# Attention by pairs: the inverse sums written 64 times side by side and transposed once for both heads

## The chip, the cores and the metric

One Trainium2 chip, one core of it. The metric is the device time of one execution in microseconds (us). TensorE (PE in the profile) multiplies, with its weight loads shown apart as PEld; VectorE is DVE, ScalarE is ACT, GpSimd is POOL, and SyncE (SP) issues most transfers.

## What is computed

The program runs two transformer blocks in a row. The change is in the attention layer of the first one: 512 latent rows, 16 query heads of 64 in 4 groups, 768 keys (512 latent and 256 context).

```python
def attend(q_blk, k, v):
    s = jnp.einsum('bqkgd,bskd->bkgqs', q_blk, k, preferred_element_type=jnp.float32) * scale
    p = jax.nn.softmax(s, axis=-1).astype(v.dtype)
    return jnp.einsum('bkgqs,bskd->bqkgd', p, v)
```

The rest (a state space layer, two mixtures of experts, and a second block with a recurrence, two more attentions and a feed-forward layer) is the same in both kernels.

## The kernel before

The program is a row of stages, each with a block of code per engine; a stage begins when the one before has ended on all engines. `attend_pairs` is one such stage. Its work is cut into 32 units: 8 pairs of heads by 4 blocks of 128 query rows. A unit holds both heads of a pair, so its scores are 128 rows by 2 x 768 columns of fp32, three banks of PSUM; units alternate between two sets of three banks.

For unit n, by name:

- **scores(n)**, TensorE, line 3179: 18 products into the unit's three banks. It may start when the banks are free, which is when the turned probabilities of unit n-2 have all been copied out of them (`copied(n - 2)`, two semaphores, one for ScalarE's copies and one for VectorE's).
- **maxima(n)**, VectorE, lines 3258 and 3261: the row maxima of both heads, then the shift for the exponential.
- **exponentials(n)**, ScalarE, line 3231: two exponentials of 128x768, which also leave the row sums, one number per row and head, in `row_stats`.
- **turn(n)**, TensorE, line 3191: 12 transposes of 128x128, back into the unit's banks.
- **copy_turned(n)**: three copies of 128x512 to SBUF. For even n ScalarE makes one (line 3238) and VectorE two (line 3272); for odd n ScalarE two and VectorE one.
- **invert(n)**, VectorE, line 3266: the inverse of the two sums of each row, 128x2.
- **output(n)**, TensorE, line 3206: 12 products with the values, which leave the transposed outputs of one head on partitions 0 to 63 and of the other on 64 to 127. Behind them, line 3210, two products per unit bring the inverse sums into the same layout: a column of inverses broadcast to 64 columns, times the identity.
- **scale_out** (VectorE, lines 3279 and 3281), **leave** (ScalarE line 3243, VectorE line 3287), once for two units: outputs times inverses, then split into a high and a low part.

Each engine's order is written out by hand. TensorE: scores(n+1), turn(n), output(n-1). VectorE: maxima(n+1), invert(n), copy_turned(n), then scale_out or leave. So VectorE's copies out of the banks of unit n come behind invert(n), and scores(n+2) waits for those copies. The `identity` that names the products of lines 3191 and 3210 is `env.ident`.

Of the kernel before, what the change touches and what calls it, by code (L numbers as in the profile page):

```python
# [15 lines left out]
P = 128  # L16
# [11 lines left out]
HD = 64  # L28
# [3080 lines left out]
def attend_pairs(env, base, pairs, keys, scale, qT, q_parts, kT, k_parts):  # L3109
# [5 lines left out]
    ps = env.ps  # L3115
    kt = keys // P
    n_units = NL * len(pairs)
    with Stage(env, base) as st:
        prob = st.sb("probabilities", [P, 2, 2 * keys])
        pT = st.sb("probabilities_turned", [P, 2, 2 * keys])  # L3120
        whole = st.sb("outputs", [P, 2, 2 * P])
        stat = st.sb("row_stats", [P, 8, 4])
        middle, score, shift, exped = st.sem("shared_bank_half"), st.sem("scores"), st.sem("shifts_ready"), st.sem("exponentials")
        inverse, turned = st.sem("inverses_ready"), st.sem("banks_turned")
        pT_a, pT_v = st.sem("turned_copied_by_act"), st.sem("turned_copied_by_dve")
        outs, scaled, high, left = st.sem("outputs"), st.sem("outputs_scaled"), st.sem("outputs_high"), st.sem("outputs_left")
# [3 lines left out]
        def spot(n, a, b):  # L3130

            return flat(ps[:, 3 * (n % 2):3 * (n % 2) + 3, :])[:, a:b]

        head = lambda r: slice(r * keys, (r + 1) * keys)
        one = lambda n, r, i: stat[:, 2 * (n % 4) + r, i:i + 1]
        by_act = lambda n: 1 + n % 2

        def copied(n):

            acts = sum(by_act(m) for m in range(n + 1))  # L3140
            return (pT_a, acts), (pT_v, 3 * (n + 1) - acts)

        @block.sync
        def _(sp):
            env.ring_.load_to(sp, len(env.ring_.ends) + SLOTS)
# [14 lines left out]
        @block.tensor  # L3160
        def _(pe):
            def scores(n):
                qs, ks = pairs[n // NL][0:2]
                i = slice(n % NL * P, (n % NL + 1) * P)
                if n % NL == 0 and n:
                    pe.wait_ge(queries, n // NL)
                if n % (2 * NL) == 0 and n:
                    pe.wait_ge(keys_, n // (2 * NL))
                if n >= 2:
                    for sem, count in copied(n - 2):  # L3170
                        pe.wait_ge(sem, count)
                w = keys // 3
                for c in ((2, 2), (0, 1), (1, 0)):
                    for m, (x, y) in enumerate(((0, 0), (0, 1), (1, 0))):
                        for r in range(2):
                            a = c[r] * w
                            if (c[r], r, m) == (0, 1, 0):
                                pe.wait_ge(middle, n + 1)
                            mm = pe.matmul(spot(n, r * keys + a, r * keys + a + w), qs[r][x][:, i], ks[r][y][:, a:a + w],
                                           start=m == 0, stop=m == 2, skip_group_check=True)  # L3180
                            if (c[r], r, m) == (2, 0, 2):
                                mm.then_inc(middle, 1)
                mm.then_inc(score, 1)

            def turn(n):
                for t in range(2 * kt):
                    if t == 0:
                        pe.wait_ge(exped, 2 * n + 1)
                    if t == 4:
                        pe.wait_ge(exped, 2 * n + 2)  # L3190
                    tr = pe.transpose(spot(n, t * P, (t + 1) * P), prob[:, n % 2, t * P:(t + 1) * P], env.ident[:])
                    if t % 4 == 3:
                        tr.then_inc(turned, 1)

            def output(n):
                vs, m = pairs[n // NL][2], n // 2
                if n % 2 == 0 and m >= 2:
                    pe.wait_ge(scaled, m - 1)
                for sem, count in copied(n):
                    pe.wait_ge(sem, count)  # L3200
                a = n % 2 * P
                rows = [slice(r * HD, (r + 1) * HD) for r in range(2)]
                for t in range(kt):
                    for r in range(2):
                        b = r * keys + t * P
                        pe.matmul(ps[rows[r], 6 + m % 2, a:a + P], vs[t], pT[:, n % 2, b:b + P], start=t == 0, stop=t == kt - 1,
                                  skip_group_check=True)
                pe.wait_ge(inverse, n + 1)
                for r in range(2):
                    mm = pe.matmul(ps[rows[r], 6 + m % 2, 2 * P + a:3 * P + a], one(n, r, 3).broadcast_to([P, HD]), env.ident[:],  # L3210
                                   start=True, stop=True, skip_group_check=True)
                if n % 2 == 1:
                    mm.then_inc(outs, 1)

            scores(0)
            for n in range(n_units):
                if n + 1 < n_units:
                    scores(n + 1)
                turn(n)
                if n >= 1:  # L3220
                    output(n - 1)
            output(n_units - 1)

        @block.scalar
# [29 lines left out]
        @block.vector  # L3254
        def _(dve):
            def maxima(n):
                dve.wait_ge(score, n + 1)
                dve.tensor_reduce(stat[:, 2 * (n % 4):2 * (n % 4) + 2, 0], spot(n, 0, 2 * keys).rearrange("p (r k) -> p r k", r=2),
                                  AX.X, ALU.max)
                dve.drain()  # L3260
                dve.tensor_scalar(stat[:, 2 * (n % 4):2 * (n % 4) + 2, 1], stat[:, 2 * (n % 4):2 * (n % 4) + 2, 0], -scale, None,
                                  ALU.mult).then_inc(shift, 1)

            def invert(n):
                dve.wait_ge(exped, 2 * n + 2)
                dve.reciprocal(stat[:, 2 * (n % 4):2 * (n % 4) + 2, 3], stat[:, 2 * (n % 4):2 * (n % 4) + 2, 2]).then_inc(inverse, 1)

            def copy_turned(n):
                for b in range(by_act(n), 3):
                    s = slice(b * HALF, (b + 1) * HALF)  # L3270
                    dve.wait_ge(turned, 3 * n + b + 1)
                    dve.tensor_copy(pT[:, n % 2, s], spot(n, s.start, s.stop)).then_inc(pT_v, 1)

            def scale_out(m):
                dve.wait_ge(outs, m + 1)
                if m >= 2:
                    dve.wait_ge(high, m - 1)
                b = ps[:, 6 + m % 2, :]
                dve.tensor_copy(whole[:, m % 2, :], b[:, 2 * P:4 * P])
                dve.drain()  # L3280
                dve.tensor_tensor(whole[:, m % 2, :], b[:, 0:2 * P], whole[:, m % 2, :], ALU.mult).then_inc(scaled, 1)

            def leave(m):
                dve.wait_ge(high, m + 1)
                p, a = m // 2, m % 2 * 2 * P
                hi, lo = (x[:, a:a + 2 * P] for x in pairs[p][3])
                dve.tensor_tensor(lo, whole[:, m % 2, :], hi, ALU.subtract).then_inc(left, 1)

            maxima(0)
            for n in range(n_units):  # L3290
                if n + 1 < n_units:
                    maxima(n + 1)
                invert(n)
                copy_turned(n)
                if n % 2 == 0 and n >= 2:
                    scale_out(n // 2 - 1)
                if n % 2 == 1 and n >= 3:
                    leave(n // 2 - 1)
            scale_out(n_units // 2 - 1)
            leave(n_units // 2 - 1)  # L3300
# [796 lines left out]
def build(nc, ins, out):  # L4097
# [20 lines left out]
    with ExitStack() as es:  # L4118
# [117 lines left out]
        for p in range(QH // 2):  # L4236
            g = 2 * p // (QH // KVH)
            vs = [kv[:, t_, KVH * HD + g * HD:KVH * HD + (g + 1) * HD] for t_ in range(NT)]
            pairs.append(([tuple(x[b, p, :] for x in halved["q"]) for b in halves_],
                          [tuple(x[b, g, :] for x in halved["k"]) for b in halves_], vs, tuple(x[:, p, :] for x in oT)))  # L4240
        attend_pairs(env, AREA - 3 * SLOT + QH // 2 * LAT, pairs, TOK, HD ** -0.5, whole["q"], halved["q"], whole["k"], halved["k"])
        stream = expert_stream(env, 1)
        project_add(env, 2 * NL * D, X, oT, KD, gate=env.mod_dram[1, 0, 2 * D:3 * D], ahead=lambda sp: stream.load_to(sp, SLOTS + 2))
# [115 lines left out]
```

## Time and profile before

| | |
|---|---|
| three runs | 3414.39, 3420.81, 3420.27 us, median 3420.27 |
| span of the profiled execution | 3415.6 us |
| TensorE busy | 3074.9 us, 90% of the span |
| VectorE busy | 1344.1 us, 39% |
| ScalarE busy | 992.2 us, 29% |
| GpSimd busy | 848.0 us, 25% |
| this stage (first product of line 3179 to the last instruction of line 3287) | 1660.3 to 1819.1 us |

The profiled execution has no time listed beside its span; the span lies within the three runs, 4.7 us below their median. Busy shares are of the whole span, over stages with different limits; the stage of the change is 4.6% of it.

### The profile page before, as it was taken

The numbers are of one execution on the slowest core, as the hardware profiler recorded it, in microseconds if no ns is written. First come the engines' busy times: TensorE is split into PE (matmuls) and PEld (weight loads), VectorE is DVE, ScalarE is ACT, GpSimd is POOL, SyncE is SP. The second block draws the span as 40 slices with busy tenths as digits, with TensorE's granted clock in tenths as the row PEclk, the third lists the DMA queues.
The fourth block names the chain that finished last, engine by engine and source line by source line (L and its number), as shares of the span: only waits on it lengthen the run. The fifth ranks groups of instructions, "written<-read, shape, count | busy, mean of one in ns | idle before, by whom it ended". The sixth has DMA issues, their size and how long they took to land. (4 is left out here: it accounts for less than half of the span.)

```text
span 3415.6 us, 41560 instructions
## 1 busy us (share of the span) xinstructions
PE 3074.9 (90%) x16557; PEld 1975.1 (58%) x16557; DVE 1344.1 (39%) x2157; ACT 992.2 (29%) x2252; POOL 848.0 (25%) x599
## 2 busy tenths in 40 slices
PE   5999997889969999979899698887998999889998
PEld 2778885667723333327687233332776646668877
DVE  1118876775321111115774221212626853433321
ACT  3112124664122121224463111111333331432211
POOL 4333333760000101022301000000432203334443
PEclk9999999999979999999999899999999999999999
DMA  5444454533199999973304999999123224132130
GB/s 216 160 165 136 154 188 155 167 105 141 45 385 401 394 403 384 403 286 138 112 2 178 356 402 410 404 412 363 56 90 108 71 105 148 50 130 99 68 138 36
DMA packets 272046, 697.22 MB, mean 204 GB/s; under 512 B 16017, under 2 KB 62957, under 8 KB 269549
## 3 DMA queue, kind: packets, MB, share of 16 engines
q1 hardware_dynamic: 263072, 672.32, 52.2%
q0 software_dynamic: 6656, 16.78, 2.0%
q10 hardware_dynamic: 2124, 5.46, 0.4%
q8 instruction: 132, 2.16, 0.3%
q14 instruction: 62, 0.50, 0.0%
HBM read 647.30 MB, written 47.22 MB: 203 GB/s over the span
## 5 line engine op out<-in xcount | busy, mean ns | idle before, releaser
L728 PE MATMUL ps<-h_parts,weights_high 128*128 128x512 f32 (+3 forms) x2560 | 743.7, 376 | 26.8 <-PEq L261 13.6
L134 POOL TENSOR_TENSOR weights_low<-ring,weights_high 128x1024 fp32r<-128x1024 f32 (+1 forms) x205 | 499.6, 2441 | 679.2 <-ACT weights_high L127 669.4
L728 PEld LDWEIGHTS ps<-h_parts,weights_high 128*128 128x128 f32 (+2 forms) x2560 | 465.0, 189 | 132.0 <-issue 26.9
L728 PE MATMUL ps<-h_parts,weights_low 128*128 128x512 f32 (+2 forms) x1280 | 478.2, 374 | 0.0
L2370 PE MATMUL ps<-area 128*32 128x512 f32 (+1 forms) x1632 | 286.3, 598 | 2.6 <-ACT area L2458 2.5
L728 PEld LDWEIGHTS ps<-h_parts,weights_low 128*128 128x128 f32 (+1 forms) x1280 | 241.9, 189 | 46.5 <-issue 0.6
L127 ACT ACTIVATE weights_high<-ring 128x1024 fp32r<-128x1024 f32 x137 | 142.8, 1053 | 250.2 <-PE ps L728 217.1
L2568 PE MATMUL ps<-area 128*64 128x512 f32 x832 | 190.0, 609 | 20.7 <-ACT area L2648 7.0
L728 PE MATMUL ps<-weights_high,h_parts 128*128 128x512 f32 x608 | 196.8, 399 | 0.0
L2370 PEld LDWEIGHTS ps<-area 128*32 128x32 f32 (+1 forms) x1632 | 84.1, 124 | 189.4 <-issue 186.6
L1192 DVE SCALAR_TENSOR_TENSOR area<-area,param_columns 128x772 f32<-128x772 f32 x128 | 182.2, 1424 | 10.3 <-issue 0.9
L2370 PE MATMUL ps<-ring,area 128*32 128x512 f32 (+1 forms) x864 | 155.4, 595 | 0.1
L2568 PEld LDWEIGHTS ps<-area 128*64 128x64 f32 x832 | 69.5, 140 | 132.6 <-issue 131.0
L2356 POOL DMA_INDIRECT summed_rows<-area,picked_half_rows x16 | 25.1, 1568 | 483.6 <-DVE area L2495 483.6
L728 PEld LDWEIGHTS ps<-weights_high,h_parts 128*128 128x128 f32 x608 | 115.1, 189 | 34.1 <-issue 7.5
L728 PE MATMUL ps<-weights_high,y_parts 128*128 128x512 f32 x384 | 126.7, 402 | 0.0
L2568 PE MATMUL ps<-ring,area 128*64 128x512 f32 x432 | 104.1, 629 | 20.0 <-DMA ring<-in_moe_w 6.8
L728 PE MATMUL ps<-weights_low,h_parts 128*128 128x512 f32 x304 | 120.4, 396 | 0.0
L2557 POOL DMA_INDIRECT area<-normed_rows,picked_rows x16 | 15.7, 981 | 396.8 <-PE ps L2574 367.1
L728 PE MATMUL ps<-weights_high,hidden_parts 128*128 128x512 f32 x352 | 111.7, 398 | 2.3 <-PEq L261 2.3
L128 POOL CAST weights_high<-ring 128x1024 fp32r<-128x1024 f32 (+1 forms) x49 | 50.7, 1035 | 252.5 <-PE ps L728 252.3
L1381 ACT ACTIVATE weight_parts<-ps,area 128x128 f32<-128x128 f32 x384 | 104.5, 387 | 29.2 <-PE ps L1307 29.0
(525 smaller groups left out, 4830.2 us busy)
## 6 DMA issues: line engine op xcount, KB each, us to landing
area<-in_moe_w SPq DMA_DIRECT2D x103, 2048.0 KB, 24.7
ring<-in_moe_w SPq DMA_DIRECT2D x54, 2048.0 KB, 26.0
weight_parts<-in_moe_w SPq DMA_DIRECT2D x35, 2048.0 KB, 24.8
ring<-in_ada_w SPq DMA_DIRECT2D x24, 2048.0 KB, 8.8
ring<-in_ssd_in_w SPq DMA_DIRECT2D x12, 2048.0 KB, 8.1
ring<-in_w_in SPq DMA_DIRECT2D x11, 2048.0 KB, 7.8
ring<-in_w_ffn_in SPq DMA_DIRECT2D x10, 2048.0 KB, 7.9
area<-x_dram SPq DMA_DIRECT2D x12, 1024.0 KB, 5.0
```

The source lines that it names most:

```text
L127: return eng.activation(hi, src, ACT.Copy)
L128: return eng.tensor_copy(hi, src)
L134: pool.tensor_tensor(lo, views[k][:, ks, cols], hi, ALU.subtract).then_inc(self.low_p, 1)
L728: mm = pe.matmul(out, a, b, start=start and n == 0, stop=stop and n == 2)
L1192: last = dve.scalar_tensor_tensor(c, pad[:, f % 2, j:j + width], col(env, "ssd_conv_w", j * 32 + f), c, ALU.mult, ALU.add)
L1381: last = act.activation(ex[:, u % 3, d, h * P:(h + 1) * P], spread_at(u, d)[:, h * P:(h + 1) * P], ACT.Exp, bias=nacum[:, c, hh:hh + 1])
L2356: pool.indirect_dma_start(out=halves, out_offset=at(env.spots, e), in_=y[e % 2], in_offset=None, compute_op=ALU.add).then_inc(added, 16)
L2370: mm = pe.matmul(ps[i * n:(i + 1) * n, bank, :], x, w, start=first, stop=last, skip_group_check=True)
L2557: pool.indirect_dma_start(out=rows_in[e % 2], out_offset=None, in_=env.xn_dram[layer], in_offset=where).then_inc(gathered[e % 2], 16)
L2568: mm = pe.matmul(ps[i * L:(i + 1) * L, bank, :], x, w, start=first, stop=last, skip_group_check=True)
```

## The change

Two instructions of each unit are replaced, and a tile of 4 x 128 columns is added. The reciprocal on VectorE now writes its two inverses 64 times each, side by side, from a broadcast read of the sums; one transpose of that 128x128 tile then gives TensorE's result for both heads, in place of the two products of line 3210. On TensorE each of those products is two passes, so a unit loses four instructions in the trace and gains one.

```diff
-        stat = st.sb("row_stats", [P, 8, 4])
+        stat, wide = st.sb("row_stats", [P, 8, 4]), st.sb("inverses_by_dim", [P, 4, P])
...
                 pe.wait_ge(inverse, n + 1)
-                for r in range(2):
-                    mm = pe.matmul(ps[rows[r], 6 + m % 2, 2 * P + a:3 * P + a], one(n, r, 3).broadcast_to([P, HD]), env.ident[:],
-                                   start=True, stop=True, skip_group_check=True)
+                tr = pe.transpose(ps[:, 6 + m % 2, 2 * P + a:3 * P + a], wide[:, n % 4, :], env.ident[:])
                 if n % 2 == 1:
-                    mm.then_inc(outs, 1)
+                    tr.then_inc(outs, 1)
...
             def invert(n):
                 dve.wait_ge(exped, 2 * n + 2)
-                dve.reciprocal(stat[:, 2 * (n % 4):2 * (n % 4) + 2, 3], stat[:, 2 * (n % 4):2 * (n % 4) + 2, 2]).then_inc(inverse, 1)
+                dve.reciprocal(wide[:, n % 4, :].rearrange("p (r d) -> p r d", r=2),
+                               stat[:, 2 * (n % 4):2 * (n % 4) + 2, 2:3].broadcast_to([P, 2, HD])).then_inc(inverse, 1)
```

On VectorE, in the middle of the stage, an even and an odd unit of before (`bank0_1` is the semaphore of the scores, `bank0_3` of the exponentials, `bank0_5` of the transposes, `bank0_8` of the outputs):

```order
L3258 TENSOR_REDUCE area<-ps 128x2 [waits bank0_1]
L3261 TENSOR_SCALAR area<-area 128x2
L3266 RECIPROCAL area<-area 128x2 [waits bank0_3]
L3272 COPY area<-ps 128x512 [waits bank0_5] x2
L3279 COPY area<-ps 128x256 [waits bank0_8]
L3281 TENSOR_TENSOR area<-ps,area 128x256
```

The same place with the change, where line numbers are two lower up to the reciprocal and one lower behind it:

```order
L3256 TENSOR_REDUCE area<-ps 128x2 [waits bank0_1]
L3259 TENSOR_SCALAR area<-area 128x2
L3264 RECIPROCAL area<-area 128x128 [waits bank0_3]
L3271 COPY area<-ps 128x512 [waits bank0_5] x2
L3278 COPY area<-ps 128x256 [waits bank0_8]
L3280 TENSOR_TENSOR area<-ps,area 128x256
```

Nothing moved on VectorE: the reciprocal keeps its place between the shift and the copies, with 128 elements a row where it had 2.

On TensorE at the end of a unit, before (`area` holds the turned probabilities, the values and the statistics; the rows of line 3179 are the first products of the next scores, `bank0_4` is the semaphore of the inverses, `bank0_6` and `bank0_7` those of the copies):

```order
L3206 MATMUL ps<-area 64x128 x11
L3210 MATMUL ps<-identity,area 64x128 [waits bank0_4]
L3210 MATMUL ps<-identity,area 64x128
L3179 MATMUL ps<-k_high_12170,q_high_12168 128x256 [waits bank0_7,bank0_6]
```

The same place with the change:

```order
L3206 MATMUL ps<-area 64x128 x11
L3209 MATMUL ps<-identity,area 128x128 [waits bank0_4]
L3179 MATMUL ps<-k_high_12170,q_high_12168 128x256 [waits bank0_7,bank0_6]
```

Here two products of 64 rows became one transpose of 128; the waits and all other rows are the same, and ScalarE, GpSimd and SyncE issue what they did.

## Rows read from the trace of the kernel before

**Rows 1.** Busy us by engine, then granted clock, DMA share and GB/s, mid-stage.

```profile
1740.00:1780.00 40.00, 38.76 (x510) 34.36 (x506) 30.32 (x53) 25.53 (x53) 0.00 (x0) 1.00 0.01 2
```

**Rows 2.** Waits in the stage: us in total, times, longest us.

```profile
DVE area L3258 <- PE ps L3179: 35.3, 31, 2.5
...
PE ps L3179 <- DVE area L3272: 7.2, 17, 0.9
```

**Rows 3.** Timeline of TensorE mid-stage: start, us; "<-" behind an idle time its releaser.

```profile
1702.14 0.39 PE L3179 MATMUL ps<-k_high,q_high 64*128 64x256 f32 x2 [0.30 <-DVE area L3272]
...
1703.40 1.53 PE L3191 MATMUL ps<-identity,area 128*128 128x128 f32 x12
1704.86 1.53 PE L3206 MATMUL ps<-area 128*64 128x128 f32 x24
1706.22 0.39 PE L3210 MATMUL ps<-identity,area 128*64 128x128 f32 x4
1706.54 0.39 PE L3179 MATMUL ps<-k_high,q_high 64*128 64x256 f32 x2
...
1711.31 0.39 PE L3179 MATMUL ps<-k_high,q_high 64*128 64x256 f32 x2 [0.31 <-DVE area L3272]
```

**Rows 4.** Timeline of VectorE over the same stretch.

```profile
1703.51 1.76 DVE L3258 TENSOR_REDUCE area<-ps 128x2 f32<-128x1536 f32 x1 [0.68 <-PE ps L3179]
...
1705.42 0.16 DVE L3266 RECIPROCAL area<-area 128x2 f32<-128x2 f32 x1
1705.49 0.67 DVE L3272 COPY area<-ps 128x512 f32<-128x512 f32 x1
...
1707.90 1.76 DVE L3258 TENSOR_REDUCE area<-ps 128x2 f32<-128x1536 f32 x1 [1.41 <-PE ps L3179]
...
1709.90 1.27 DVE L3272 COPY area<-ps 128x512 f32<-128x512 f32 x2
```

**Rows 5.** All reciprocals grouped by line and shape: busy us, mean ns of one.

```profile
L3266 DVE RECIPROCAL area<-area 128x2 f32<-128x2 f32 x32 | 5.1, 160 | 0.0
L933 DVE RECIPROCAL area<-area 128x384 f32<-128x384 f32 x1 | 2.6, 2552 | 0.1
L3613 DVE RECIPROCAL area<-area 128x32 f32<-128x32 f32 x2 | 0.7, 352 | 0.6 <-ACT area L3492 0.6
L2767 DVE RECIPROCAL area<-area 128x64 f32<-128x64 f32 x1 | 0.6, 554 | 0.1
```

**Rows 6.** Two scores while GpSimd was busy: unit 4's and unit 7's.

```profile
1682.03 0.39 PE L3179 MATMUL ps<-k_high,q_high 64*128 64x256 f32 x2 [0.64 <-DVE area L3272]
...
1697.38 0.39 PE L3179 MATMUL ps<-k_high,q_high 64*128 64x256 f32 x2 [0.94 <-DVE area L3272]
```

**Rows 7.** Start of the stage: reciprocals of units 0 and 1, and what follows them.

```profile
1667.25 0.17 DVE L3266 RECIPROCAL area<-area 128x2 f32<-128x2 f32 x1
...
1668.42 0.69 DVE L3272 COPY area<-ps 128x512 f32<-128x512 f32 x1 [1.01 <-PE ps L3191]
...
1674.42 0.15 DVE L3266 RECIPROCAL area<-area 128x2 f32<-128x2 f32 x1
...
1675.19 0.69 DVE L3272 COPY area<-ps 128x512 f32<-128x512 f32 x1 [0.62 <-PE ps L3191]
...
1676.91 0.39 PE L3179 MATMUL ps<-k_high,q_high 64*128 64x256 f32 x2
```

**Rows 8.** End of the stage: VectorE's last copy of turned probabilities.

```profile
1814.01 0.69 DVE L3272 COPY area<-ps 128x512 f32<-128x512 f32 x1 [0.94 <-PE ps L3191]
```

**Rows 9.** TensorE's clock at the stage's start and in another stretch (columns of rows 1).

```profile
1670.00:1672.00 2.00, 1.88 (x18) 1.92 (x18) 0.00 (x0) 0.00 (x0) 1.87 (x2) 0.50 0.00 0
...
2980.00:3000.00 20.00, 16.48 (x65) 10.68 (x64) 6.59 (x24) 9.71 (x24) 5.78 (x4) 1.00 0.37 122
```

**Rows 10.** Timeline of TensorE at half clock.

```profile
1670.12 0.58 PE L3179 MATMUL ps<-k_high,q_high 64*128 64x256 f32 x2 [0.88 <-DVE area L3272]
...
1672.34 2.82 PE L3191 MATMUL ps<-identity,area 128*128 128x128 f32 x12
```

## The prediction

> **What bounds the kernel now.** I read three things in turn: what is busy in the stage, who waits for whom, and the order of events inside a unit. The first alone misleads. In the middle of the stage TensorE is busy for 38.76 of 40 us, VectorE for 30.32, and no transfers run [rows 1], so any microsecond taken from TensorE looks like a gain. The list of waits says otherwise: 17 times, for 7.2 us together, TensorE's scores wait for a VectorE copy of line 3272 [rows 2], the copy that frees the banks. VectorE in turn waits 31 times, 35.3 us, for scores. These two waits are the two halves of one loop.
>
> The timeline shows the loop. I call the time from one scores' start to the next a step. One step, 1702.14 to 1706.54, is 4.40 us; the next, to 1711.31, is 4.77 [rows 3]; they alternate, 9.17 for two. In the first, VectorE makes one copy behind the reciprocal, in the second two [rows 4]. The two-copy step ends with TensorE idle for 0.31 until the copy is done: VectorE's chain (scores, maxima, reciprocal, copies) is what ends last. Its copies end at 1709.90 + 1.27 = 1711.17 and the scores start 0.14 later. In the one-copy step the copy ends at 1705.49 + 0.67 = 1706.16; with the same 0.14 the scores could start at 1706.30. They start at 1706.54 without an idle time, because TensorE is still at work. So a one-copy step has a slack of 0.24 on VectorE's chain, and a two-copy step has none.
>
> **What the change removes.** On TensorE, the four passes of line 3210 hold up what follows from 1706.22 to 1706.54, 0.32 us; the transpose that replaces them should take about 1.46 / 12 = 0.12, from the 12 transposes that run from 1703.40 to 1704.86 [rows 3]. That is 0.1 to 0.2 us a step off TensorE's half of the loop. It is worth nothing where VectorE's chain ends last.
>
> **What it adds.** The reciprocal has 128 elements a row where it had 2, and its place in the order is on the chain: behind the shift, ahead of the copies that free the banks. No reciprocal of 128 stands in the trace, but its neighbours do: 160 ns for 2 elements, 352 for 32, 554 for 64, 2552 for 384 [rows 5]. From 64 to 384 it is 1998 / 320 = 6.24 ns an element, from 32 to 64 it is 6.31. So 128 take 554 + 64 x 6.25 = 954 ns, and the addition is 0.795 us a unit. As a lower bound, if reading each sum 64 times over cost no more than 64 elements do: 0.39. That bound I hold for unlikely, since the engine writes 128 results anyway.
>
> The Trainium skill's page "VectorE: DVE Perf Modes", section "First, the fixed hardware budget", says that the reciprocal is an iterated division with a repeat count of 8; with that page's clock of 0.96 GHz (section "Specifications") an estimate from it is 8.3 ns an element, an addition of 1.05 us a unit. The trace's 6.24 to 6.31 speak against it, and the sum goes by the trace; what 8.3 would give is a rival below.
>
> **Which steps pay.** Steps that VectorE's chain already ends pay the whole 0.795. The others first use up their 0.24 and pay 0.555. (TensorE's 0.1 to 0.2 lies in its own waits then.) The first scores that can pay are those of unit 4, at 1682.03 [rows 6]: the reciprocals of units 0 and 1 end before work that waits for TensorE anyway. At 1667.25 the longer one would end at 1668.20, and the copy behind it started at 1668.42 after an idle of 1.01. At 1674.42 it would end at 1675.37, the copy would run 0.1 to 0.2 us late and end at about 1676.0, still ahead of the next scores at 1676.91 [rows 7]. From unit 4 to unit 31 there are 28 steps. Of the 17 waits, one is that of unit 2, 14 are the two-copy steps of units 4, 6, ... 30, and two are one-copy steps that VectorE's chain ended late while GpSimd was at work, such as the 0.94 at 1697.38 [rows 6]. So 16 steps pay 0.795 and 12 pay 0.555: 12.7 + 6.7 = **19.4 us**.
>
> At the end of the stage the reciprocal of unit 31 costs nothing: VectorE's copy there had waited 0.94 us for TensorE's transposes [rows 8], which covers 0.795. Nothing later gives time back: no transfer runs in the stage [rows 1] that could get further in a longer one, and the next stage begins when this one ends.
>
> Added to the span of the profiled execution, 3415.6, that is 3435.0; added to the median of the three runs, 3420.3, it is 3439.7. I forecast 3438, nearer to the median.
>
> **The rivals.**
>
> *A: the reciprocal is dearer, at the page's 8 repeats.* With 1.05 us more a unit, 16 x 1.05 + 12 x 0.81 = 26.5 us, 3442 to 3447. Against it: four shapes on one line at 6.2 to 6.3 ns. Chance 6%.
>
> *B: it is cheaper, because 64 reads of the same number are served as one.* With the lower bound of 0.39 it is 16 x 0.39 + 12 x 0.15 = 8.0 us, 3424 to 3428; half of this case is a slowdown that can't be told from none. A measurement of this kernel tells about 0.2%, 6.8 us, from no change. Chance 8%.
>
> *C: not slower, TensorE is the bound.* The busy share of 97% [rows 1] speaks for it. It needs a VectorE chain that keeps its length, that is a reciprocal whose addition stays within the slack of 0.24, 0.40 us in all; or one that fell into the idle time ahead of the maxima, 0.68 and 1.41 us in two steps [rows 4], which would hold it whole. From that point on the 12 free one-copy steps gain 0.1 to 0.2 from the shorter output, and the other 16 steps at most the 0.08 that the short reciprocal now holds the copy up (1705.42 to 1705.49): a gain of 2.5 to 3.7 us, 3412 to 3418. Even that is within 0.2%, since VectorE's chain ends the two-copy steps. Against it: in the written order the reciprocal stands behind the maxima, and each neighbour in rows 5 is above 0.40 from 64 elements on. Chance 4%, most of it no change.
>
> *D: the clock of TensorE falls.* Longer waits leave gaps of about 0.6 to 1.1 us in every step, and near the start of this stage the granted clock was at half, 1.2 GHz [rows 9], behind a long wait of TensorE. There scores took 2.22 us where they take 1.26, and the transposes 2.82 where they take 1.53 [rows 10, 3], about 1.8 times. Steps of 4.3 x 1.8 = 7.7 us instead of 4.59 on average would be 88 us over 28 steps: about 3506. The Trainium skill's "TensorE: Matmul & The Clock Gate", section "Part 4: PE-mode transpose", says that a transpose doesn't count as busy for that clock the way a product does, and this change turns products into transposes and adds idle time. Against it: with the 12 transposes of a unit the clock stands at 1.00 [rows 1], and a stretch of another stage with 3.5 of 20 us idle has 1.00 too [rows 9]; the change leaves TensorE about 18% idle (8.6 of 10.5 us in two steps). Chance 4%.
>
> **How the numbers follow.** The forecast has the remaining 78%. Slower by over 0.2%: forecast, A, D, and half of B, 92%. Within 0.2%: half of B and most of C, 7%. Faster: 1%. The range runs from the upper end of B to the upper end of A, 3428 to 3447, which also takes in the 5 us by which the span and the median differ; D, C and part of B are outside.
>
> **What would show it.** Right: the reciprocal of the stage near 954 ns; two-copy steps near 5.56 us and one-copy steps near 4.95, 10.5 for two; TensorE's waits for line 3271's copies (3272 before) up from 17 to about 30 in number and from 7 to about 30 us in total; the stage some 19 us longer, and the stages behind it as long as before; one transpose in place of four passes, and TensorE's busy time in the stage down by a few us with no effect. Wrong: a reciprocal of 0.4 us or below, or of over 1.1; steps that stay at 9.2 for two; a granted clock below 1.00 in the middle of the stage; or a difference in later stages that outweighs the 19 us.

## The result, and the profile with the change

The kernel with the change takes 3433.55 us (median of 6 runs, 3431.66 to 3437.07), the kernel before beside it 3414.03: 19.5 us more, a ratio of 1.0057 with a 95% interval from 1.0048 to 1.0067. It is slower, by what the sum gave, 19.4 us, as far as the interval can tell, which is 16.4 to 22.9 us. The forecast of 3438 us was 4.5 too high, because it started near the median of three runs, 3420.27; over all six runs the kernel before has 3414.03. The span of its profiled execution is 3432.1 us, 16.5 more than that of before.

The same part of the timeline as [rows 4], VectorE with the change:

```profile
1713.82 0.95 DVE L3264 RECIPROCAL area<-area 128x128 f32<-128x128 f32 x1
1714.68 1.22 DVE L3271 COPY area<-ps 128x512 f32<-128x512 f32 x2
...
1717.41 1.76 DVE L3256 TENSOR_REDUCE area<-ps 128x2 f32<-128x1536 f32 x1 [0.69 <-PE ps L3179]
...
1719.33 0.95 DVE L3264 RECIPROCAL area<-area 128x128 f32<-128x128 f32 x1
1720.19 0.63 DVE L3271 COPY area<-ps 128x512 f32<-128x512 f32 x1
...
1722.33 1.76 DVE L3256 TENSOR_REDUCE area<-ps 128x2 f32<-128x1536 f32 x1 [1.19 <-PE ps L3179]
```

The reciprocal holds the copy behind it up for 0.86 us (1713.82 to 1714.68) where it was 0.08. TensorE beside it, for [rows 3]:

```profile
1713.26 1.53 PE L3206 MATMUL ps<-area 128*64 128x128 f32 x24
1714.72 0.33 PE L3209 MATMUL ps<-identity,area 128*128 128x128 f32 x1
1716.05 0.38 PE L3179 MATMUL ps<-k_high,q_high 64*128 64x256 f32 x2 [1.00 <-DVE area L3271]
...
1718.77 1.53 PE L3206 MATMUL ps<-area 128*64 128x128 f32 x24
1720.23 0.33 PE L3209 MATMUL ps<-identity,area 128*128 128x128 f32 x1
1720.96 0.38 PE L3179 MATMUL ps<-k_high,q_high 64*128 64x256 f32 x2 [0.41 <-DVE area L3271]
```

TensorE is done early and now waits in both kinds of step, 1.00 and 0.41 us, where it waited 0.31 in one and not at all in the other. The one-copy step 1716.05 to 1720.96 is 4.91 us (before 4.40). The maxima, which stand at the same point of each step, start 5.50 and 4.92 us apart, 10.42 for two steps where it was 9.17.

The waits of the stage, for [rows 2] (us in total, times, longest):

```profile
DVE area L3256 <- PE ps L3179: 32.7, 30, 2.5
...
PE ps L3179 <- DVE area L3271: 22.8, 28, 3.2
```

TensorE's wait for VectorE's copies has gone from 7.2 us in 17 waits to 22.8 in 28; VectorE's own wait has hardly changed. The busy times and the granted clock of the middle of the stage, for [rows 1], and the reciprocals as a group, for [rows 5]:

```profile
1740.00:1780.00 40.00, 34.38 (x427) 29.46 (x424) 31.62 (x49) 22.31 (x46) 0.00 (x0) 1.00 0.01 1
```

```profile
L3264 DVE RECIPROCAL area<-area 128x128 f32<-128x128 f32 x32 | 30.3, 946 | 0.0
```

A busy share of TensorE that falls from 97% to 86% while the stage gets longer says that TensorE isn't the bound. The first scores begin at 1659.1 and the next stage's first product at 1837.28, so the stage takes 178.2 us, 19.1 more than before (159.1, counted in the same way). The rest of the span is 2.6 us shorter; nothing in the change explains that, and single executions of the kernel before differ by more (3408.8 to 3420.8 us).

### The profile page after: what moved, and what is told of

Its sections match the earlier page's. It is cut to its first block and busy times, and to the rows that moved or that the text cites. A ratio compares the mean times of both kernels' runs of the same rounds, so it can differ in the third digit from the quotient of the medians.

```text
span 3432.1 us, 41364 instructions
## 1 busy us (share of the span) xinstructions
PE 3079.3 (90%) x16457; PEld 1972.8 (57%) x16461; DVE 1369.2 (40%) x2157; ACT 990.3 (29%) x2252; POOL 846.2 (25%) x599
```

## The experiments

Two theories were to be told apart. **Theory 1**, that of the prediction: the reciprocal's 128 elements lie on VectorE's chain to the copies that free the banks, and TensorE's part is worth nothing. **Theory 2**: the transpose itself costs, since TensorE takes it up later behind the products of 64 columns, or by its clock. Each kernel was run beside the kernel before on the same chip; the first four were compared with a median of 3415.5 us, the others with 3414.2.

**e1: the wide reciprocal alone.** The tile of 64 inverses side by side, but the two products of before, each reading its half of it.

```diff
-tr = pe.transpose(ps[:, 6 + m % 2, 2 * P + a:3 * P + a], wide[:, n % 4, :], env.ident[:])
+for r in range(2):
+    mm = pe.matmul(ps[rows[r], 6 + m % 2, 2 * P + a:3 * P + a], wide[:, n % 4, rows[r]], env.ident[:],
+                   start=True, stop=True, skip_group_check=True)
...
```

> The reciprocal of 128 elements as in the change, but the two products of before, which read their 64 columns each from the new tile. Theory 1 (the reciprocal lies on VectorE's chain to the copies that free the banks, and TensorE's part of the change is worth nothing): about as slow as the change, 17 to 21 us above before, steps of 5.5 and 4.9 us. Theory 2 (the transpose is what costs, by its hand-over from products of 64 columns, where it stands 0.17 us after the last of them, or by TensorE's clock): 0 to 3 us above before.

Measured: 3438.5 us, 23.0 above before, ratio 1.0066 (1.0051 to 1.0081); the stage takes 178.0 us, the change's 178.2. Its six runs spread over 17 us, and its interval overlaps the change's, so the 23.0 can't be told from the change's 19.5; the two stages agree. VectorE's rows are those of the change:

```profile
1714.86 0.95 DVE L3266 RECIPROCAL area<-area 128x128 f32<-128x128 f32 x1
1715.72 1.22 DVE L3273 COPY area<-ps 128x512 f32<-128x512 f32 x2
```

The reciprocal alone makes the whole slowdown of the stage. Theory 2 has nothing left to explain.

**e2: the transpose alone**, of a constant tile, with the reciprocal of 2 elements back in its place.

```diff
+pool.memset(wide[:], 1.0).then_inc(filled, 1)
...
-dve.reciprocal(wide[:, n % 4, :].rearrange("p (r d) -> p r d", r=2),
-               stat[:, 2 * (n % 4):2 * (n % 4) + 2, 2:3].broadcast_to([P, 2, HD])).then_inc(inverse, 1)
+dve.reciprocal(stat[:, 2 * (n % 4):2 * (n % 4) + 2, 3], stat[:, 2 * (n % 4):2 * (n % 4) + 2, 2]).then_inc(inverse, 1)
```

> The reciprocal of 2 elements of before, and one transpose as in the change, but of a tile that is set to 1.0 once, so the outputs are left unscaled by the inverse sums. Theory 1: the two-copy steps stay as before, the one-copy steps, which TensorE ends, change by what the transpose is longer or shorter than the two products, which the trace of the change puts at 0.1 us longer: 0 to 3 us above before. Theory 2: 15 us above before or more.

Measured: 3417.2 us, 1.7 above before, ratio 1.0005 (0.9996 to 1.0014), no difference that can be told. The steps show more than the total: two-copy steps 4.77 as before, one-copy steps 4.45 where before had 4.41. They also tell it more cleanly, since with the tile's filling GpSimd's work stands 0.5 us later beside VectorE's: the steps up to unit 3 are 2.3 us shorter together, those of units 4 to 8 are 3.0 longer, and the stage is 160.5. TensorE at the end of a one-copy step:

```profile
1718.72 1.53 PE L3208 MATMUL ps<-area 128*64 128x128 f32 x24
1720.18 0.33 PE L3211 MATMUL ps<-identity,area 128*128 128x128 f32 x1
1720.44 0.39 PE L3181 MATMUL ps<-k_high,q_high 64*128 64x256 f32 x2
```

From the first output product to the next scores it is 1.72 us; in [rows 3] it is 1706.54 - 1704.86 = 1.68. The transpose is shorter than the products, 0.26 until the scores start against 0.32, but it starts 1.46 us behind the first output product where they started 1.36 behind it. Ahead of it the weight loads (PEld) stand idle for 0.17 us, 32 times of 32 in the change; ahead of line 3210 they never did. The change saves TensorE nothing.

**e3: the wide reciprocal behind VectorE's copies**, so that it lies in the time in which VectorE waits for scores.

```diff
-                invert(n)
                 copy_turned(n)
+                invert(n)
```

> The change with the reciprocal moved behind VectorE's copies of the same unit. Theory 1: it falls into the time in which VectorE waits for scores, 0.7 to 1.4 us a step, and the copies start earlier than before by 0.08: from 4 us below before to 2 above. The maxima may start 0.2 us late in two-copy steps. Theory 2: no different from the change, 16 to 20 us above before.

Measured: 3421.4 us, 5.9 above before, ratio 1.0014 (1.0004 to 1.0024). Most of the 19.5 comes back, as theory 1 has it, but not all, so the range that was expected is missed. In the middle of the stage two steps take 4.75 + 4.43 = 9.18, as before. The expected 0.08 a step isn't there: behind the two copies the reciprocal now makes the next maxima 0.04 late (1.41 us from scores to maxima instead of 1.37), and in the other steps TensorE's output is 0.04 longer, as in e2. The 3.2 us that its stage is longer come from the part in which GpSimd still works. There the split of line 3286, now behind the reciprocal, starts while GpSimd's 2.4 us subtraction runs and ends only after it:

```profile
1692.22 2.38 POOL L134 TENSOR_TENSOR weights_low<-ring,weights_high 128x1024 fp32r<-128x1024 f32 x1
1692.49 2.38 DVE L3286 TENSOR_TENSOR outputs_low<-area,outputs_high 128x256 fp32r<-128x256 f32 x1
```

The next shift for the exponential then meets the next subtraction and takes 1.66 us instead of 0.17, TensorE waits 3.23 us for a copy, and its granted clock is 0.50 in the 2 us from 1702 on.

**e4: the inverses spread by ScalarE.** The reciprocal of 2 elements, a ScalarE copy of 128x128 behind the exponentials of each unit, and the transpose.

```diff
...
+act.wait_ge(inverse, n + 1)
+act.activation(wide[:, n % 4, :].rearrange("p (r d) -> p r d", r=2),
+               stat[:, 2 * (n % 4):2 * (n % 4) + 2, 3:4].broadcast_to([P, 2, HD]), ACT.Copy).then_inc(spread_, 1)
...
```

> The reciprocal of 2 elements, one copy of ScalarE per unit that writes the inverses 64 times side by side behind its exponentials, and one transpose as in the change. Theory 1: ScalarE has the time (about 60% busy in the stage), so 0 to 3 us above before, as with the constant tile. Theory 2: as slow as the change.

Measured: 3417.9 us, 2.4 above before, ratio 1.0008 (0.9998 to 1.0017); steps of 4.78 and 4.46, the same as with the constant tile, and a stage of 159.9 us. The whole computation with one transpose costs nothing that can be told from before, if the 64 copies aren't made by the reciprocal.

**e5: the reciprocal twice.** A second one of 128 elements per unit, into a spare tile.

```diff
...
+dve.reciprocal(spare[:, n % 4, :].rearrange("p (r d) -> p r d", r=2),
+               stat[:, 2 * (n % 4):2 * (n % 4) + 2, 2:3].broadcast_to([P, 2, HD]))
```

> The change with a second reciprocal of 128 elements per unit into a spare tile, on VectorE ahead of the first. Theory 1: every step of the change is ended by VectorE's chain, so each pays the whole of the second, 0.87 us from start to start: steps of 6.38 and 5.78, 24 to 27 us more than the change, 41 to 47 above before. If the gaps of TensorE, then 30% of the stage, bring its clock down, 60 us or more above before. A theory by which the change's 19 us come from elsewhere in the stage: less than 10 us more than the change.

Measured: 3459.9 us, 45.8 above before, ratio 1.0134 (1.0115 to 1.0152). The stage runs from 1658.2 to 1861.86, 203.7 us, 25.5 more than the change. The second reciprocal adds 0.81 us from start to start, and the undisturbed steps from unit 8 on are 6.32 and 5.73, the change's 5.51 and 4.91 and 0.81 on top:

```profile
1753.54 0.95 DVE L3265 RECIPROCAL area<-area 128x128 f32<-128x128 f32 x1
1754.40 0.90 DVE L3267 RECIPROCAL area<-area 128x128 f32<-128x128 f32 x1
1755.21 1.22 DVE L3274 COPY area<-ps 128x512 f32<-128x512 f32 x2
```

So every step from unit 8 on pays in full once the slack is gone. Eight of them pay more, four of these with 6.66 to 7.08 us. In them the granted clock falls to half, 1.2 GHz, behind waits of TensorE of up to 1.8 us (columns as in [rows 1], here slices of 2 us):

```profile
1704.00:1706.00 2.00, 1.23 (x19) 0.86 (x15) 2.00 (x4) 1.88 (x4) 0.00 (x0) 1.00 0.00 0
1706.00:1708.00 2.00, 0.96 (x12) 0.99 (x14) 1.65 (x4) 0.24 (x1) 0.00 (x0) 0.86 0.00 0
1708.00:1710.00 2.00, 2.00 (x15) 1.78 (x14) 0.96 (x1) 0.17 (x1) 0.00 (x0) 0.50 0.00 0
1710.00:1712.00 2.00, 2.00 (x21) 1.83 (x21) 1.92 (x4) 1.66 (x3) 0.00 (x0) 0.78 0.01 4
```

That the total lies in the expected range is partly chance: these eight steps add 3.2 us that the range of theory 1 didn't hold, and the steps of units 4 to 7, beside GpSimd's work, pay 1.2 us together and not 4 x 0.81 = 3.2.

**e6: the change, with ScalarE making two of the three copies in every unit.**

```diff
-        by_act = lambda n: 1 + n % 2
+        by_act = lambda n: 2
```

> The change with ScalarE making two of the three copies in every unit, VectorE one. Theory 1: all steps become one-copy steps of 4.92, so 14 x 0.59 = 8 us come off the change: 9 to 13 us above before. If ScalarE's second copy makes the exponentials late, less of it comes off.

Measured: 3427.2 us, 13.0 above before, ratio 1.0037 (1.0023 to 1.0050); a stage of 170.9 us, 7.3 less than the change. From unit 8 on the steps are 4.92 (one is 5.28), with TensorE waiting in each:

```profile
1741.24 0.39 PE L3179 MATMUL ps<-k_high,q_high 64*128 64x256 f32 x2 [0.41 <-DVE area L3271]
...
1746.17 0.39 PE L3179 MATMUL ps<-k_high,q_high 64*128 64x256 f32 x2 [0.41 <-DVE area L3271]
```

Taking a copy off VectorE shortens the chain by that copy, which is what theory 1 says of it.

**e7: the kernel before, with the same edit of `by_act`.**

> The kernel before with ScalarE making two of the three copies in every unit. Theory 1: the two-copy steps, which VectorE's chain ends at 4.77, become one-copy steps that TensorE ends at 4.41: 14 x 0.36 = 5 us off, 3 to 6 us below before. If ScalarE's second copy makes the exponentials late, no gain.

Measured: 3411.2 us, 3.0 below before, ratio 0.9988 (0.9979 to 0.9997); a stage of 154.7 us, 4.4 shorter. From unit 8 on the steps are 4.40 (one is 4.53), and TensorE no longer waits for the copy there:

```profile
1713.09 0.39 PE L3179 MATMUL ps<-k_high,q_high 64*128 64x256 f32 x2
...
1717.49 0.39 PE L3179 MATMUL ps<-k_high,q_high 64*128 64x256 f32 x2
```

This version is faster than both kernels, than the one before by 0.1%.

**e8: e7 with the narrow reciprocal behind VectorE's copies**, the edit of e3.

> The same as the run before this one, with the reciprocal of 2 elements behind VectorE's copies. Theory 1: VectorE's chain is 0.08 us shorter, but TensorE ends the steps in the middle of the stage at 4.41 already, so within 1 us of the run before this one, 3 to 7 us below before.

Measured: 3411.2 us, 3.0 below before, ratio 0.9993 (0.9984 to 1.0001); a stage of 154.5 us with steps of 4.40. By its interval alone it can't be told from before; its stage agrees with that of e7. As expected, the 0.08 on VectorE's chain is worth nothing where TensorE ends the steps.

## Why the prediction was right

**The bound.** That VectorE's chain ends the two-copy steps and has 0.24 us of slack in the others was right. The change and e1 show it by their waits, e5 and e6 by moving the chain by a known amount in each direction: e5 gets its 0.81 in every undisturbed step from unit 8 on, e6 the 0.59 of a copy in each two-copy step there.

**The reciprocal.** Forecast 954 ns, measured 946. The slope is (946 - 160) / 126 = 6.24 ns an element, as between the neighbours in [rows 5]. Rival A would have been some 1.2 us. It was an estimate from the repeat count of 8 in the Trainium skill's "VectorE: DVE Perf Modes", section "First, the fixed hardware budget"; the trace differs, at 6.0 cycles of the 0.96 GHz of that page's section "Specifications". Rival B, 64 reads served as one, is out too.

**What a step pays.** The forecast was 0.795 and 0.555; the middle of the stage has 5.51 - 4.77 = 0.74 and 4.91 - 4.40 = 0.51. About 0.05 a step was sized too high, because VectorE's copy behind the long reciprocal is shorter than the one behind the short reciprocal, 0.63 against 0.67 and 1.22 against 1.27 for two. That was on no row of before. TensorE's waits came to 22.8 us, not to the 30 or so that were expected, for this reason and because its output became no shorter (below).

**The steps beside GpSimd's work.** This is where two errors met. Of the 19.1 us of the stage, the 23 steps from the start of unit 8's maxima on bring 12 x 0.51 + 11 x 0.74 = 14.3 (forecast 15.4), and the five ahead of them, of units 4 to 8, 4.8 (forecast 4.0). Those five aren't evenly longer: from 5.11, 4.86, 5.07, 5.41 and 4.77 us they went to 5.93, 5.63, 7.74, 5.25 and 5.51. The maxima of units 4, 5 and 6 started at 1683.40, 1688.26 and 1693.33 before; with the change one step is 7.74:

```profile
1682.86 1.76 DVE L3256 TENSOR_REDUCE area<-ps 128x2 f32<-128x1536 f32 x1 [0.69 <-PE ps L3179]
...
1685.91 2.37 POOL L134 TENSOR_TENSOR weights_low<-ring,weights_high 128x1024 fp32r<-128x1024 f32 x1
1686.18 2.39 DVE L3286 TENSOR_TENSOR outputs_low<-area,outputs_high 128x256 fp32r<-128x256 f32 x1
...
1688.49 1.75 DVE L3256 TENSOR_REDUCE area<-ps 128x2 f32<-128x1536 f32 x1
...
1689.61 2.35 POOL L134 TENSOR_TENSOR weights_low<-ring,weights_high 128x1024 fp32r<-128x1024 f32 x1
...
1690.32 1.66 DVE L3259 TENSOR_SCALAR area<-area 128x2 f32<-128x2 f32 x1
...
1694.11 0.39 PE L3179 MATMUL ps<-k_high,q_high 64*128 64x256 f32 x2 [3.20 <-DVE area L3271]
...
1696.13 2.33 PE L3191 MATMUL ps<-identity,area 128*128 128x128 f32 x12
...
1696.23 1.76 DVE L3256 TENSOR_REDUCE area<-ps 128x2 f32<-128x1536 f32 x1 [1.44 <-PE ps L3179]
```

The longer reciprocal moved VectorE's split of line 3286, two inputs in SBUF, onto one of GpSimd's subtractions, and it took 2.39 us where it takes 0.41 alone. The Trainium skill says so in "SBUF — State Buffer", section "🔬 SBUF: two separate sides": a VectorE operation with two SBUF inputs and a GpSimd operation that reads SBUF exclude each other for a whole instruction. The trace agrees: 1686.18 + 2.39 = 1688.57, just behind the end of GpSimd's at 1688.28. In e1, with the same reciprocal, the split takes 2.39 us too; before it took 0.66 in this place.

The split was only the first of three things. It made the maxima of unit 5 late by 0.7 us. The shift for the exponential behind them (line 3259) then fell into GpSimd's next subtraction and took 1.66 us where it takes 0.17 in the middle of the stage; it ended at 1691.98, GpSimd's at 1691.96. Such shifts had been held up before the change too, and at other units, which had made two one-copy steps late there:

```profile
1686.67 0.66 DVE L3287 TENSOR_TENSOR outputs_low<-area,outputs_high 128x256 fp32r<-128x256 f32 x1
...
1695.17 1.41 DVE L3261 TENSOR_SCALAR area<-area 128x2 f32<-128x2 f32 x1
```

And behind the 3.20 us that TensorE waited for unit 6's scores its granted clock fell towards half, in slices of 2 us with the change:

```profile
1694.00:1696.00 2.00, 1.89 (x18) 1.82 (x18) 0.72 (x2) 0.42 (x1) 1.44 (x1) 0.60 0.00 0
1696.00:1698.00 2.00, 2.00 (x12) 1.88 (x11) 1.76 (x1) 0.60 (x1) 0.00 (x0) 0.55 0.00 0
```

From these scores to the maxima it was 2.12 us instead of 1.37, and the transposes took 2.33 instead of 1.53. So the step of 7.74 is a two-copy step of 5.51 with 1.49 for the shift and 0.75 for the slower scores.

The reciprocal itself was never held up, 939 to 954 ns in all 32. The prediction hadn't looked at what happens when VectorE's work moves against GpSimd's; that the two errors nearly cancel was luck.

**What TensorE gains.** Here a step of the prediction failed: the output's end was to become 0.1 to 0.2 us shorter, and it is 0.04 longer, as e2 and e4 show by their one-copy steps. The 0.10 us by which the transpose starts later behind products of 64 columns than another such product wasn't in the 1.46 / 12 from which it was worked out, since those 12 stand behind one another. In the forecast this term counted for nothing, so the total didn't suffer. Rival C would have had no gain from it even with a free reciprocal, as e2 and e4 show.

**The clock.** Rival D didn't happen in the middle of the stage, where the granted clock is 1.00 with the change. In one place, the 4 us from 1694 on, it did, behind a wait of 3.20 us, and cost about 1.1 us in two steps (0.75 in the one, 5.25 - 4.92 = 0.33 in the next), not 88. With another 0.81 us of wait in each step (e5) the clock falls to half in some of them.

## What to carry to other kernels

Here a reciprocal on VectorE paid 6.24 ns for each element of a row, so take it on as few elements as there are numbers, and let something cheaper spread the result. Before shortening a busy engine, look for the wait that recurs in every round: here an engine at 97% that waited 0.3 us for a copy wasn't the one to relieve, and an instruction added ahead of that copy was paid in full in each round, less the slack where there was some. And a delay of a few tenths of a microsecond isn't only added up: check which VectorE instructions on SBUF it moves against GpSimd's.

## What was not expected of the hardware

- A single fp32 transpose of 128x128 between products of 64 columns and the next scores takes no less of TensorE's time than two products of 64 columns side by side (1.72 against 1.68 us from the first output product to the next scores): it starts 0.10 us later behind the same products.
- VectorE's 128x512 copy out of PSUM is 0.63 us behind a reciprocal of 128 elements and 0.67 behind one of 2, the pair 1.22 and 1.27; why was not tried.
- TensorE's granted clock fell to 0.50, the level of 1.2 GHz, again and again in e5, where TensorE waited 1.81 and 1.22 us in turn; with waits of 1.00 and 0.41 in the change it stayed at 1.00 in the middle of the stage, and from unit 4 on it fell only behind the one wait of 3.20.
- VectorE's shift of 128x2 for the exponential, 0.17 us in the middle of the stage, took 1.66 us beside a GpSimd subtraction (at 1690.32 with the change) and ended with it; the reciprocals beside GpSimd's work took no longer than the others, at most 954 ns.
